# A mixture-of-experts layer on one Trainium2 core: expert outputs added into DRAM residual rows by accumulating indirect DMAs, in place of a slot array and gathers

### Which function is being tuned?

```python
x = x + mixed @ w_out
xn2 = rmsnorm(x, norm2_g).reshape(n * t, D_MODEL)
x = x + hierarchical_moe(xn2, w_group, b_group, w_fine, b_fine, w_gate, w_up, w_down)
# hierarchical_moe: act = silu(hg) * hu * gates[:, :, None]   (two experts a token have a gate that isn't 0)
#                   return jnp.einsum('nef,efd->nd', act, w_down)
y_prompt, y_sample = rmsnorm(yp, final_g), rmsnorm(ys, final_g)
```

### Which lines change?

The slot array, its zeros and all gathers of the final stage go. In their place is `x3_d` (x_rows in the profile), an array of 1161 rows in DRAM: row 0, a row for each token at its number plus 1, and 128 spare rows. SP stores each tile of `x2` there as soon as DVE has it, ahead of the store of the normalized rows, and then initializes the spare rows and row 0 with copies. Routing tables now hold the token number plus 1, so that 0 marks an empty slot; DVE derives `slot_row`, the row to which each slot's output belongs, empty slots going to the spare row of their partition. For each expert tile POOL copies one column of `slot_row`, waits until both halves of the output are there and until the transfer of the tile before has landed, and issues an indirect DMA that adds the 128 rows of `y_sb[k]` into `x3_d`. The wait is there since two tiles can hold the same token. In the final stage SP waits for the last additions, loads nine plain tiles into `x2`, each with a semaphore of its own, and ACT, POOL and DVE do the norm; DVE writes its result in place and SP stores it. The two additions of each tile on DVE go.

```diff
@@ SP
-                for x in range(FILL // 4):
-                    sp.dma_start(y_d[ds((i * (FILL // 4) + (LEAST_TILES + x)) * P, P), :].rearrange("p (c f) -> p c f", c=KC), zeros).then_inc(y_filled, 16)
...
             def store_xn2(t, k):
+                sp.wait_ge(x2_ready, t + 1)
+                sp.dma_start(x3_rows(t), x2_at(t)).then_inc(x2_stored, 16)
                 sp.wait_ge(xn2_ready, t + 1)
                 sp.dma_start(xn2_d[cols(t), :], xn2[k][0:rows_of(t), :]).then_inc(xn2_stored[k], 16)
...
+            sp.dma_start(x3_d[NT + 1:ROWS, :], x2[:, 0, :]).then_inc(x2_stored, 16)
+            sp.dma_start(x3_d[0:1, :], x2[0:1, 0, :]).then_inc(x2_stored, 16)
...
+            for k in range(2):
+                added = sp.value_load(plan[0:1, PL_STORED + k:PL_STORED + k + 1], min_val=8 * LEAST_TILES, max_val=8 * SLOT_TILES)
+                sp.wait_ge(y_stored[k], added)
+                sp.sem_inc(sp_held, 1)
+            for t in range(ALLT):
+                sp.dma_start(x2_at(t), x3_rows(t)).then_inc(x3_arrived[t], 16)
+            for t in range(ALLT):
+                dst = y_sample[:, 0, :] if t == TILES else y_prompt[0][cols(t), :]
                 sp.wait_ge(out_ready, t + 1)
-                sp.dma_start(dst, out_rows[k][0:n, :]).then_inc(out_stored[k], 16)
+                sp.dma_start(dst, x2_at(t)).then_inc(out_stored, 16)
@@ POOL
-            def tile(u, k):
+            def tile(u, k, before_it):
                 gather_x(u + 3, 1 - k)
+                pool.tensor_copy(add_i[k][:, :], slot_row[:, col(u)]).then_inc(add_staged, 1)
+                pool.wait_ge(add_staged, u + 1)
                 pool.wait_ge(y_left_ready, u + 1)
                 pool.wait_ge(y_right_ready, u + 1)
+                if not isinstance(u, int) or u >= 1:
+                    pool.wait_ge(y_stored[1 - k], before_it)
                 pool.sem_inc(pool_held, 1)
-                pool.dma_start(y_d[cols(u), :], y_sb[k]).then_inc(y_stored[k], 16)
+                pool.indirect_dma_start(x3_d, at_row(add_i[k][:, :]), y_sb[k], None, compute_op=ALU.add).then_inc(y_stored[k], 16)
...
-            for k in range(LB):
-                gather_pair(k, k, P)
...
+            with pool.Fori(0, TILES) as t:
+                rsqrt(2, t, ms3_ready, eps3_added, rstd3_ready, P)
@@ DVE
-            dve.tensor_copy(slot_tok[:, 0:PLANNED], bank[:, 2, 0:PLANNED]).then_inc(slots_ready, 1)
+            dve.tensor_scalar(slot_tok[:, 0:PLANNED], bank[:, 2, 0:PLANNED], -1.0, 0.0, ALU.add, ALU.max).then_inc(slots_ready, 1)
+            st.then(dve.tensor_scalar(empty[:, :], bank[:, 2, 0:PLANNED], 0.0, None, ALU.is_equal))
+            dve.scalar_tensor_tensor(out=slot_row[:, :], in0=empty[:, :], scalar=dump_row[:, 0:1], in1=bank[:, 2, 0:PLANNED],
+                                     op0=ALU.mult, op1=ALU.add).then_inc(rows_made, 1)
...
-                st.then(dve.tensor_tensor(x2_of(t), x2_of(t), pair_rows[k][0][0:n, :], ALU.add))
-                dve.tensor_tensor(x2_of(t), x2_of(t), pair_rows[k][1][0:n, :], ALU.add).then_inc(x3_ready, 1)
```

More of the change, by code:

```diff
@@ L66 @@
 XB = 4
-LB = 3
+ROWS = 1 + NT + P
 EPS = 1e-5
@@ L145, in hybrid_layer_step @@
         iota_row = sb("iota_row", [P, P])
-        iota_p = sb("iota_p", [P, 1])
+        dump_row = sb("dump_row", [P, 1])
         steps128 = sb("steps128", [P, ALLT])
@@ L243, in hybrid_layer_step @@
         projecting.close()
-        last = ExitStack()
-        last_flat = alloc(last, "last_flat", [P, 3 * LB * D])
-        last.close()
         table = ExitStack()
@@ L287, in hybrid_layer_step @@
         slot_tok = alloc(second, "slot_tok", [P, PLANNED + 1], I32)
+        empty = alloc(second, "empty", [P, PLANNED])
+        slot_row = alloc(second, "slot_row", [P, PLANNED], I32)
         tok_i = [alloc(second, f"tok_i{i}", [P, 1], I32) for i in range(2)]
-        pair_i = [[alloc(second, f"pair_i{i}_{j}", [P, 1], I32) for j in range(2)] for i in range(LB)]
+        add_i = [alloc(second, f"add_i{i}", [P, 1], I32) for i in range(2)]
         second.close()
@@ L640, in _ @@
             tiles_used = pool.value_load(plan[0:1, PL_TILES:PL_TILES + 1], min_val=LEAST_TILES, max_val=SLOT_TILES)
-            with pool.Fori(0, LEAST_TILES // 2) as i:
+            pool.wait_ge(rows_made, 1)
+            pool.wait_ge(x2_stored, 16 * (ALLT + 2))
+            for u in range(2):
+                tile(u, u, 16)
+            with pool.Fori(1, LEAST_TILES // 2) as i:
                 for k in range(2):
-                    tile(i * 2 + k, k)
+                    tile(i * 2 + k, k, i * 16 + 16 * k)
             with pool.Fori(LEAST_TILES // 2, SLOT_TILES // 2) as i:
@@ L646, in _ @@
                     with pool.If(i * 2 + k < tiles_used):
-                        tile(i * 2 + k, k)
+                        tile(i * 2 + k, k, i * 16 + 16 * k)
                         pool.sem_inc(pool_held, 1)
[L651 to L667, removed]
-                gather_pair(k, k, P)
-            with pool.Fori(0, ALLT // LB - 2) as i:
-                for k in range(LB):
-                    rstd3(i * LB + k)
-                    gather_pair(i * LB + (k + LB), k, P)
-            for k in range(LB):
-                t = ALLT - 2 * LB + k
-                rstd3(t)
-                gather_pair(t + LB, k, rows_of(t + LB))
-            for t in range(ALLT - LB, ALLT):
-                rstd3(t, rows_of(t))
+            with pool.Fori(0, TILES) as t:
+                rsqrt(2, t, ms3_ready, eps3_added, rstd3_ready, P)
+            rsqrt(2, TILES, ms3_ready, eps3_added, rstd3_ready, NS)
         @block.scalar
@@ L895, in _ @@
                         act.sem_inc(act_held, 1)
-            def norm3(t):
+            for t in range(ALLT):
                 n = rows_of(t)
-                act.wait_ge(x3_ready, t + 1)
-                squares(2, t, x2[0:n, t, :] if isinstance(t, int) else x2[:, ds(t, 1), :].rearrange("p o d -> p (o d)"), junk, ms3_ready, n)
-            norm3(0)
-            with act.Fori(1, TILES) as t:
-                norm3(t)
-            norm3(TILES)
+                act.wait_ge(x3_arrived[t], 16)
+                squares(2, t, x2[0:n, t, :], junk, ms3_ready, n)
         @block.tensor
@@ L1738, in _ @@
                         dve.sem_inc(dve_held, 1)
[L1741 to L1747 removed]
+            dve.wait_ge(gf_in, 16)
+            for t in range(ALLT):
                 n = rows_of(t)
                 dve.wait_ge(rstd3_ready, t + 1)
[L1750 to L1752 removed]
+                dve.scalar_tensor_tensor(out=x2_of(t), in0=x2_of(t), scalar=rstd[2][0:n, col(t)], in1=gf[0:n, :],
                                          op0=ALU.mult, op1=ALU.mult).then_inc(out_ready, 1)
[L1755 to L1767 removed]
 CONST_ALL = 28
```

51 lines of the change are left out of this document (10 added, 41 removed).

### What does the profiler show before the change?

The page is one execution under the profiler, slowest core; times in us unless marked ns, Lnnn a source line. Parts: engine busy times, 40 slices in busy tenths (PEclk is TensorE's granted clock), DMA queues, the critical chain, the costliest instruction groups (busy, mean ns, idle before and its releaser), DMA issues.

```text
span 875.1 us, 13573 instructions
## 1 busy us (share of the span) xinstructions
PE 713.0 (81%) x3990; PEld 624.9 (71%) x3991; DVE 467.6 (53%) x620; ACT 313.2 (36%) x536; POOL 154.9 (18%) x218
## 2 busy tenths in 40 slices
PE   3799999799999999669999923898999998998000
PEld 2699996699998998558888822777788877887000
DVE  4611142744745746654233267687866778753355
ACT  4421211331434223512212104466665567642111
POOL 2400000020020110100000003022232222211574
PEclk9999998789999998679999955899999999999555
DMA  7621034104134000262010108779988889932574
GB/s 240 119 63 44 25 105 120 44 6 121 49 108 134 24 24 1 73 226 89 25 48 24 48 2 289 239 251 379 356 285 264 290 283 364 339 140 96 198 263 144
DMA packets 77624, 129.95 MB, mean 149 GB/s; under 512 B 17827, under 2 KB 50867, under 8 KB 77573
## 3 DMA queue, kind: packets, MB, share of 16 engines
q1 hardware_dynamic: 67588, 93.25, 32.8%
q0 software_dynamic: 10000, 36.25, 11.5%
HBM read 99.37 MB, written 31.17 MB: 149 GB/s over the span
## 4 chain that ended last, share of the span: by engine, by line
PE 51%; issue 28%; DVE 6%; POOL 6%; DMA 4%; ACT 2%; POOLq 0%; DVEq 0%; ACTq 0%; SPq 0%
PE banks L930 43%; PE banks L1179 2%; DMA b_w_raw<-in_w_up_dram 2%; POOL b_crs L594 2%; PE banks L1136 1%; POOL b_last_flat L657 1%; PE banks L920 1%; DVE b_el L1634 1%; POOL b_rstd L553 1%; POOL b_pair_i L653 1%; POOL b_at_r L590 1%; PE banks L1127 1%; DMA b_mixedT<-xn_rows,b_tok_i 1%; DMA b_last_flat<-y_slots,b_pair_i 1%; DVE b_pTs L1249 1%
## 5 line engine op out<-in xcount | busy, mean ns | idle before, releaser
L930 PE MATMUL banks<-b_xTh,b_wl 128*128 128x344 f32 x432 | 142.4, 330 | 0.7 <-DVE b_xTl L1256 0.7
L930 PE MATMUL banks<-b_xTl,b_wh 128*128 128x344 f32 x432 | 139.9, 324 | 0.0
L930 PE MATMUL banks<-b_xTh,b_wh 128*128 128x344 f32 x432 | 139.7, 323 | 0.0
L930 PE MATMUL banks<-b_eh,b_xgl 128*128 (+1 forms) x208 | 86.2, 414 | 11.6 <-DVE b_el L1634 7.5
L930 PEld LDWEIGHTS banks<-b_xTh,b_wl 128*128 128x128 f32 x432 | 83.0, 192 | 4.3 <-issue 3.4
L930 PE MATMUL banks<-b_eh,b_xgh 128*128 (+1 forms) x208 | 83.3, 401 | 0.0
L930 PE MATMUL banks<-b_el,b_xgh 128*128 (+1 forms) x208 | 83.2, 400 | 0.0
L930 PEld LDWEIGHTS banks<-b_xTl,b_wh 128*128 128x128 f32 x432 | 83.0, 192 | 0.0
L930 PEld LDWEIGHTS banks<-b_xTh,b_wh 128*128 128x128 f32 x432 | 82.9, 192 | 0.0
L717 ACT COPY b_hcb<-banks 128x344 f32<-128x344 f32 x36 | 16.0, 445 | 147.3 <-PE banks L930 147.3
L930 PE MATMUL banks<-b_w_oh,b_mix_l 128*128 128x512 f32 x144 | 59.2, 411 | 5.0 <-DVE b_mix_l L1484 2.6
(11 more groups left out here) (289 smaller groups left out, 1392.3 us busy)
## 6 DMA issues: line engine op xcount, KB each, us to landing
b_w_raw<-in_w_gate_dram SPq DMA_DIRECT2D x32, 512.0 KB
y_slots<-b_mixedT POOLq DMA_DIRECT2D x25, 512.0 KB
y_slots<-b_v_tok SPq DMA_DIRECT2D x16, 512.0 KB, 5.5
b_w_raw<-in_w_up_dram SPq DMA_DIRECT2D x16, 512.0 KB
b_junk<-in_w_up_dram SPq DMA_DIRECT2D x16, 512.0 KB
b_gf<-in_w_down_dram SPq DMA_DIRECT2D x16, 512.0 KB, 6.3
b_mixedT<-in_w_down_dram SPq DMA_DIRECT2D x16, 512.0 KB, 7.8
b_w_raw<-in_w_in_dram SPq DMA_DIRECT2D x14, 512.0 KB
```

What stands on the lines that cost most here:

```text
L930: mm = pe.matmul(out, lhs[:, c, 0:n], rhs(c), start=c == 0 and x == 0, stop=c == chunks - 1 and x == 2)
```

### What were the times without the change?

| what | value |
|---|---|
| median of 3 runs (877.65, 879.04, 883.89) | 879.04 us |
| span of the profiled execution, first to last instruction | 875.1 us |
| PE busy in the span | 713.0 us (81%) |
| DVE, ACT, POOL busy | 467.6, 313.2, 154.9 us |
| data moved | 129.95 MB |
| writes of expert tiles to the slot array | 25 |

### Did it help?

New time over old: 0.9735, so faster.

The changed kernel takes 855.36 us (median of 4 runs, 854.69 to 862.39), the kernel before 878.35 beside it (4 runs, 875.54 to 883.89): a ratio of 0.9735, with a 95% interval of 0.9681 to 0.979. The prediction was 857. The profiled execution has a span of 852.9 us and took 854.69 us itself, so 1.8 us lie around the span.

A forecast was written before the change was run, and what follows sets the result against it. PE sets the pace in the expert tiles, with DMA also full in two stretches; POOL's queue paces the final stage. 875.1 - 34.1 + 12.0 + 0.4 = 853.4 us of span, with 3.9 more 857 us; range 840 to 912.

The forecast's parts named there:

- The final stage: After the last expert output: addition, plain loads and POOL-paced tiles replace gathers, ending at 841.0; -34.1 us (-28.6 to -37.7).
- Bandwidth in the loop: Expert tiles: each addition makes one more pass, 1.3 us of every DMA engine; +12 us, bounds 0 to 31.
- The serial wait: POOL, expert tiles: a loaded addition lands in 9.7 us, just under the 9.9 us period, so waiting costs nothing.
- 0.9 us of cover: Token gathers on POOL: used 11.9 us after issue, loaded landing 11.0; the addition's issue takes 0.4 of this margin.
- Two of the prediction's own signs: POOL's waits: ended by the addition before in the slower rival; additions landing below 10 us under load in the forecast.
- the slower rival: POOL's wait in expert tiles: additions take 12.4 us without overlap and set the period; +60 us, 907 us, chance 0.24.
- POOL and the gathers: POOL in the expert loop: one more index copy falls into existing waits, issue 0.97 instead of 0.57 us; cost nothing.
- Routing, zeros, stores of x2: Before the expert tiles: two small DVE operations cost +0.4 us; dropped zero writes and new stores change nothing.
- the point of decision: Expert tiles: the slower rival decides from 9.9 + 32.7/24 = 11.3 us an addition.
- The 3.9 us that I added: Around the profiled span: the median of the runs stands 3.9 us above it, added to 853.4 for 857 us.

The follow-up runs named there:

- plain scatter: Changed kernel with the addition taken out of the indirect DMA: rows are written at the same places, with the same wait for the tile before; 842.66 us.
- plain slots: Changed kernel, each expert tile written by direct DMA to slots nothing reads, without addition, index copy or wait for the tile before; 843.6 us.
- second plain write: Kernel before, with each expert tile written a second time to an array that nothing reads and no new wait; 891.0 us against 879.15.
- the four kernels: The changed kernel, its two unaltered repeats and zeros back, all with full additions and the serial wait: 855.36, 855.36, 854.61 and 857.0 us.
- the two arrays: Changed kernel, even tiles added into one array and odd into another, so an addition waits for the one two tiles before; 851.29 us.
- zeros back: Changed kernel with the 16 zero writes at the projections put back, into an array nothing reads, and SP's wait for them; 857.0 us.
- Add twice: Changed kernel, each expert tile added a second time into an array nothing reads, one addition after the other in POOL's chain; 1018.28 us.

### Why was the prediction right, step by step?

**The final stage.** Predicted 841.0 - 807.9 = 33.1 us from the last output to the end, measured 33.6 (32.9 to 33.6 in three traces). The sum held better than its terms. From the last output to SP's first load I had 6.2 us, measured 7.9. Half of that is the addition, which lands after 6.2 us instead of 5.3. The other half is a misreading: I let it be issued at 808.1, but the earlier trace rows has the last write start at 808.7, and the addition starts 1.0 us after DVE's copy. The same distance is 5.1 us in plain scatter and 4.4 in plain slots, so what waits for an addition starts 2.8 us later than behind the same write without adding. The first load to ACT's start took 3.2 us (827.24 to 830.48) instead of 4.3, a tile 1.8 instead of 1.7, and the end after DVE's last 3.9 instead of 4.9. That POOL would have the longest step, with DMA close behind, is what the rows show: 1.72 us a tile on POOL at a DMA share of 0.98 to 1.03. Plain slots shows that this stage alone brings 35 us.

**Bandwidth in the loop.** Predicted +12. The loop lost 8.6 by the means (247.0 against 238.4), and of this only some 3 are left without the serial wait. This term was too large, by a factor of some four: I charged each pass whole in the full stretches and its price was even low (1.3 against the 1.7 us measured), but most of it did hide. A second plain write showed 6.5. Neither number is more than a size: both are single traces, and outside the middle even kernels without any addition differ by 2 to 4 us (the first six intervals take 61.4 to 63.8 us, the last nine 88.4 to 92.7). In the middle, where I charged 1.6, no cost of the extra pass shows.

The Trainium skill's account of a reduce (Collectives: The Full Stack, "The bandwidth ceiling: the fold count and why AG ≠ RS ≠ AR"), two source reads for one write at half the rate, agrees with the direction here: 0.21 us on top of about 0.15 for a row, somewhat over twice. The runs don't show which part of it is the read.

**The serial wait.** This is the step that failed: "The new wait on POOL then costs nothing". I had the loaded landing at 9.7 us, just under the period of 9.9; the profile says 10.0, 9.2 and 9.3 in the median of the three loaded stretches. The size is near what I said. What I held it against was wrong in two ways. I took 9.9 us, the mean over the whole loop, but in the stretch where PE is full the tiles come faster. And I left out the handover, the 0.8 us from a landing to the start of the next addition. The writes of before, from 625 to 720, came in turns:

```profile
634.54 0.57 POOL L625 DMA_DIRECT2D y_slots<-b_mixedT  x1 [5.05 <-DVE b_mixedT L1698]
...
644.54 0.57 POOL L625 DMA_DIRECT2D y_slots<-b_mixedT  x1 [6.99 <-DVE b_mixedT L1698]
...
653.44 0.57 POOL L625 DMA_DIRECT2D y_slots<-b_mixedT  x1 [5.55 <-DVE b_mixedT L1698]
...
663.50 0.57 POOL L625 DMA_DIRECT2D y_slots<-b_mixedT  x1 [7.03 <-DVE b_mixedT L1698]
```

The intervals are 10.0, 8.9 and 10.1 us, and the nine of the middle 85.7 / 9 = 9.5. In the changed kernel the additions from 631.51 to 720.27 are a chain in which each of nine intervals ends with the addition before: (720.27 - 631.51) / 9 = 9.9 us, a mean landing of 9.0 and the handover. That is more than the 9.5, so the chain holds the tiles back.

A short interval by itself doesn't cost. In plain scatter five writes wait for the one before, and start 1.3 to 2.0 us behind DVE's copy instead of 1.0; each time the delay is made up in the next, longer interval, and the middle takes 85.7 us, as before. In the changed kernel the delay stays, at 1.9 to 4.4 us behind DVE's copy from 641.58 to 712.63. In the kernels that leave out empty slots only two additions in a row are late, twice in the middle, but by up to 5.2 us, and that costs as well.

It reaches PE through POOL's order: the next token gather stands behind the waiting addition (no run changed that order; what shows it is whose rows PE waits for). The prediction saw that only 0.9 us of cover were left there and charged them with 0.4 us of issue alone. What PE waited for from 570 us on, in the changed kernel and nowhere in before:

```profile
PE banks L1152 <- DMA b_mixedT<-xn_rows,b_tok_i: 3.5, 3, 1.7
```

All of it lies in the middle. There the four kernels lose 5.2 us by the mean (91.0 against 85.7), of which 3.5 to 4.4 are this wait; in two of the four the granted clock is also 0.98 instead of 1.00, with PE busy for 86.9 us instead of 85.0. Over the whole loop the two arrays give 6 us for the wait (247.0 to 241.3), and 3 to 5 with empty slots left out (241.8 or 243.3 to 238.5). Two of the prediction's own signs stood for the slower rival or against the forecast: most waits ended by the addition before, and landings under load of up to 11.0 us.

So the sum came out well by luck in part. In the spans it was off by 0.5 us (852.9 against 853.4), made of -34.1 against -33.6 in the tail, +12 against +7.5 in the loop, where bandwidth was too high and the wait too low, and +0.4 against +3.9 for the start of the loop, which is scatter. That the final stage gives back far more than the loop loses is no luck.

**POOL and the gathers.** The new copy cost nothing that shows. PE's waits for gathered rows went from none to 3.5 us in three waits from 570 us on, and to 8.6, 3.7 and 7.9 in the other traces of the changed kernel and with zeros back; with the two arrays there are none again.

**Routing, zeros, stores of x2.** No cost of the zeros shows, by experiment. The +0.4 of two DVE operations can't be told within a start that scatters by 6 us.

**The slower rival** put the point of decision at 11.3 us an addition. Add twice shows the mechanism and its price per step, 8.3 us in a chain; the changed kernel, with 9.9 us a step where the chain holds, stayed below the point. But the mechanism was at work in it. The 3.9 us that I added for what lies around the span were 1.8 in the profiled execution and the rest spread; the median hid that.

### What carries over to other kernels?

When each step of a loop must wait for the landing of a transfer of the step before, add the handover to its loaded landing (here 9.0 + 0.8 us) and compare the sum with the mean period of the busiest stretch (9.5), not of the whole loop (9.9). A delay of a microsecond in a short interval was made up in the next one; a chain slower than the stretch was not. Look too at what stands behind the wait on the same queue, here the gathers. An accumulating DMA replaces a whole stage of gathers and additions at the end by work that lies beside the compute, and that was worth about three times what it cost here (35 us against 12). It still paid with the chain slightly above the period, and no longer with a chain of double length. Price such a transfer by the engine time of its queue, not by its bytes.

### What did the runs show of the hardware?

- An indirect addition of 128 rows of 4 KB takes 1.7 us more of each DMA engine than the same indirect write, and on an almost idle queue lets what waits for it start 2.8 us later (7.9 against 5.1 us after the last output). It lands there after 6.2 us. The bytes in the profile are the same, 27.79 MB on POOL's queue.
- Chained additions run at 8.3 us each, with a DMA share of 0.77 (add twice), and at 9.9 us beside the weight stream (changed). The next one starts 0.79 to 0.89 us after the landing of the one before.
- POOL shows 1.60 to 2.66 us for the issue of an indirect addition, 0.99 to 1.97 for an indirect write and 0.57 for a direct one.
- A bound that leaves out 36% of the rows takes 13.4% of POOL's queue to 10.8%, and with the gathers bounded too to 9.1%. The bytes fall from 27.79 to 23.15 and 16.93 MB, but the packet count stays at 7632.
